# Gated DeltaNet scan: chunk matrices that do not need the state are formed in the tile preparation

## The chip, the cores and the metric

One Trainium2 chip, all 8 NeuronCores, the same program on each with its own data. The time is device microseconds of the slowest core, from one launch. There is no exchange between the cores.

## The reference, cut to what matters

One layer of a hybrid backbone: norm and adaLN modulation, one input projection, two groups of heads (gated DeltaNet and mLSTM, each scanned forward and backward), an output projection, and an FFN of width 8192. Model width 2048. The change concerns the DeltaNet group: 8 heads, key and value width 128, chunks of 64 tokens.

```python
def gated_delta_chunked(q, k, v, g, beta, s0):
    ...
    decay = jnp.exp(jnp.where(incl, gc[..., :, None] - gc[..., None, :], -jnp.inf))
    kb = kc * bc[..., None]
    lower = jnp.where(strict, jnp.einsum('bnhik,bnhjk->bnhij', kb, kc) * decay, 0.0)
    a_mat = lower + jnp.eye(CHUNK, dtype=lower.dtype)
    rhs = jnp.concatenate([vc * bc[..., None], kb * jnp.exp(gc)[..., None]], axis=-1)
    sol = lax.linalg.triangular_solve(a_mat, rhs, left_side=True, lower=True, unit_diagonal=True)
    u, w = sol[..., :dv], sol[..., dv:]
    attn = jnp.einsum('bnhik,bnhjk->bnhij', qc, kc) * decay
    qg = qc * jnp.exp(gc)[..., None]
    kd = kc * jnp.exp(g_last[..., None] - gc)[..., None]
    def step(s, xs):
        qg_i, kd_i, u_i, w_i, attn_i, gl_i = xs
        v_new = u_i - jnp.einsum('bhck,bhkv->bhcv', w_i, s)
        o = jnp.einsum('bhck,bhkv->bhcv', qg_i, s) + jnp.einsum('bhij,bhjv->bhiv', attn_i, v_new)
        s = s * jnp.exp(gl_i)[..., None, None] + jnp.einsum('bhck,bhcv->bhkv', kd_i, v_new)
        return s, o
```

Put into the two lines below it, `v_new` gives o = (qg - attn w) s + attn u and s' = (exp(gl) - kd^T w) s + kd^T u: the brackets do not need the state s.

## The kernel before, in words

Each core holds 1024 tokens in 8 tiles of 128 tokens, two chunks of 64 in each, and four slots of 256 tokens. The stages follow one another: norm and adaLN columns; the input projection's gates; the 8 DeltaNet heads; the 4 mLSTM heads; output projection and FFN in two halves of 512 tokens.

For a DeltaNet head, Python generators write out the order of the instructions, and each engine takes its own in that order. A `yield` ends a step. `a_prologue` (L757) is the background for the next head: four projections of 128 columns with their weight loads on POOL's queue (`proj_gen`, L746), convolution and SiLU, norms, and 16 transposes, 86 steps. `a_pre` (L811) prepares one tile in one direction: loads `bc` on SP's queue, Gram products, mask adds on VectorE, exponentials on ScalarE, the products `M`, `L`, `R`, `qg` on POOL, then the inverse of the triangular matrix by squaring (k = 1 to 6: `P`, `Q`, `R` in fp32, TensorE then copies), and at last u and w. `a_scan` (L898) carries the state of one direction over a tile's two chunks.

`run_multi` (L943) works in rounds. A round takes one step of each foreground generator, then one of each background generator, then one of the next head's prologue. It ends when the foreground is done. In pass s the foreground is the scan of tile s in both directions and the preparation of tile s+1, and the background the preparation of tile s+2. The starting part gives tile 0 eight steps alone and then the rest beside tile 1's first steps. After the 8 passes the head's end follows: four adaLN blocks (`mod_block`) and the sum of both directions, its norm and its gate.

Waits come from a tracker (`_track`, L117). A `SubTile` (L35) shares the reader and writer lists of its bank, so a PSUM bank counts as one tile: a product that writes anywhere in it waits for all copies out of it that stand before, a reader waits for the last product written to it, and readers on two engines wait for each other in order. The preparation's 12 regions (`PRE_PS`, L707), one third of `PSS` and the adaLN columns lie in four banks; each direction's scan has one bank (`SCAN_PS`, L708), in which `wsp`, `ops_` and `kvp` lie side by side.

Of the kernel before, what the change touches and what calls it, by code (L numbers as in the profile page):

```python
# [5 lines left out]
F32 = mybir.dt.float32  # L6
BF16 = mybir.dt.bfloat16
# [233 lines left out]
NTILE = 8  # L241
# [50 lines left out]
def build(stage=99):  # L292
# [48 lines left out]
    def tt(eng, out, a, b, op, r, w):  # L341
        return fw.op(eng, lambda e: e.tensor_tensor(out, a, b, op), r=r, w=w)  # L342
# [6 lines left out]
    def stt(eng, out, a, s, b, op0, op1, r, w):  # L349
        return fw.op(eng, lambda e: e.scalar_tensor_tensor(out, a, s, b, op0, op1), r=r, w=w)  # L350

    def cp(eng, out, in_, r, w):
        if eng == 'act':
            return fw.op('act', lambda e: e.activation(out, in_, AF.Copy), r=r, w=w)  # L354
        return fw.op(eng, lambda e: e.tensor_copy(out, in_), r=r, w=w)  # L355

    def mm(out, lhsT, rhs, start, stop, r, w):
        return fw.op('pe', lambda e: e.matmul(out, lhsT, rhs, start=start, stop=stop), r=r, w=w)  # L358
# [325 lines left out]
    KNBs = [fw.sbs("knb%d" % i, [128, NT], BF16) for i in range(2)]  # L684
    KTs = [fw.sbs("kt%d" % i, [128, NTILE, 128], BF16) for i in range(2)]
    VTs = [fw.sbs("vt%d" % i, [128, NTILE, 128], BF16) for i in range(2)]
    OO = [fw.sbs("oo%d" % i, [128, NTILE, 128], F32) for i in range(2)]
    OSS = fw.sbs("oss", [128, NTILE], F32)
    JNK = fw.sbs("jnk", [128, 128], BF16)
    UG = [RP(fw, "ug%d_" % i, [128, 128], F32, 4, scoped=True) for i in range(2)]  # L690
# [1 line left out]
    CH = [[RP(fw, "ch%d_%d_" % (i, j), [128, 128], F32, 8, scoped=True) for j in range(2)] for i in range(2)]  # L692
    KK = [RP(fw, "kk%d_" % i, [128, 128], F32, 1, scoped=True) for i in range(2)]
    QK = [RP(fw, "qk%d_" % i, [128, 128], F32, 1, scoped=True) for i in range(2)]
    UU = [RP(fw, "uu%d_" % i, [128, 128], F32, 3, scoped=True) for i in range(2)]
    TTB = [RP(fw, "ttb%d_" % i, [128, 128], BF16, 2, scoped=True) for i in range(2)]
    WT = [RP(fw, "wt%d_" % i, [128, 128], BF16, 3, scoped=True) for i in range(2)]
    ATT = [RP(fw, "att%d_" % i, [128, 128], BF16, 3, scoped=True) for i in range(2)]
    QG = [RP(fw, "qg%d_" % i, [128, 128], BF16, 3, scoped=True) for i in range(2)]
    KBG = [RP(fw, "kbg%d_" % i, [128, 128], BF16, 2, scoped=True) for i in range(2)]  # L700
    KD = [RP(fw, "kd%d_" % i, [128, 128], BF16, 3, scoped=True) for i in range(2)]
    VBt = [RP(fw, "vbt%d_" % i, [128, 128], BF16, 2, scoped=True) for i in range(2)]
    VN = [RP(fw, "vn%d_" % i, [128, 128], BF16, 2, scoped=True) for i in range(2)]
    SA = [fw.sbs("sa%d" % i, [128, 128], F32) for i in range(2)]
    SAb = [fw.sbs("sab%d" % i, [128, 128], BF16) for i in range(2)]

# [101 lines left out]
    for h in range(8):  # L808
        QN, KNB, KT, VT, GRAW = QNs[h % 2], KNBs[h % 2], KTs[h % 2], VTs[h % 2], GRAWs[h % 2]
        bg = [a_prologue(h + 1) if h + 1 < 8 else None]  # L810
        def a_pre(s, d):  # L811
# [75 lines left out]
            ups = DPS[0]  # L887
            mm(ups[:], ttb[:], vb[:], True, True, [ttb, vb], [ups])
            wps = DPS[1]
            mm(wps[:], kbg[:], ttb[:], True, True, [kbg, ttb], [wps])  # L890
            yield
            uu = UU[d].get()
            cp('act', uu[:], ups[:], [ups], [uu])
            wt = WT[d].get()
            cp('dve', wt[:], wps[:], [wps], [wt])
            pre_out[(s, d)] = (uu, wt, att, qg, kd)

        def a_scan(s, d):  # L898
            t = s if d == 0 else NTILE - 1 - s
            col = d * 8 + h  # L900
            uu, wt, att, qg, kd = pre_out.pop((s, d))
            S, Sb = SA[d], SAb[d]
            for ci in range(2):
                c = ci if d == 0 else 1 - ci
                po = c * 64
                first_in_slot = (t % 2 == 0 and c == 0) if d == 0 else (t % 2 == 1 and c == 1)
                last_in_slot = (t % 2 == 1 and c == 1) if d == 0 else (t % 2 == 0 and c == 0)
                if first_in_slot:
                    if s == 0:
                        fw.dma('sp', S[:], sdelta[d, h], w=[S])  # L910
                    else:
                        ts('dve', S[:], S[:], FLG[:, 0:1], None, ALU.mult, None, [S, FLG], [S])
                    cp('act', Sb[:], S[:], [S], [Sb])
                    yield
                wsp = SCAN_PS[d][0]
                mm(wsp[:], wt[:], Sb[:], True, True, [wt, Sb], [wsp])
                yield
                vn = VN[d].get()
                tt('dve', vn[po:po + 64, :], uu[po:po + 64, :], wsp[po:po + 64, :], ALU.subtract, [uu, wsp], [vn])
                yield  # L920
                ops_ = SCAN_PS[d][1]
                mm(ops_[:], qg[:], Sb[:], True, False, [qg, Sb], [ops_])
                mm(ops_[:], att[po:po + 64, :], vn[po:po + 64, :], False, True, [att, vn], [ops_])
                kvp = SCAN_PS[d][2]
                mm(kvp[:], kd[po:po + 64, :], vn[po:po + 64, :], True, True, [kd, vn], [kvp])
                yield
                cp('act', OO[d][po:po + 64, t, :], ops_[po:po + 64, :], [ops_], [OO[d]])
                stt('dve', Sb[:], S[:], EG[:, t, c, col:col + 1], kvp[:], ALU.mult, ALU.add, [S, EG, kvp], [Sb])
                stt('dve', S[:], S[:], EG[:, t, c, col:col + 1], kvp[:], ALU.mult, ALU.add, [S, EG, kvp], [S])
                if last_in_slot:  # L930
                    sg = STG.get()
                    cp('pool', sg[:, 0:128], S[:], [S], [sg])
                    fw.dma('sp', st_delta[slot_of(t), d, h], sg[:, 0:128], r=[sg])
                yield
# [385 lines left out]
```

How the kernel before makes its waits and increments, by code:

```python
        def run(e, eng):  # L188
            waited = {}
            for o in streams[e]:
                need = {}
                for d in o.deps:
                    k = id(d.sem)
                    if waited.get(k, (None, 0))[1] >= d.semval:
                        continue
                    if k not in need or need[k][1] < d.semval:
                        need[k] = (d.sem, d.semval)
                for k, (s, v) in need.items():
                    eng.wait_ge(s, v)
                    waited[k] = (s, v)
                ins = o.fn(eng)
                if self.debug:
                    try:
                        self.names[ins.ins.name] = o.tile
                    except Exception:
                        pass
                if o.needs_inc:
                    if o.is_dma:
                        ins.then_inc(o.sem, 16)
                    else:
                        ins.then_inc(o.sem, 1)
            if e == 'sp':
                for s, v in finals:
                    eng.wait_ge(s, v)
```

## Time and profile before

| | |
|---|---|
| timed runs, median of 2 | 4898.27 us (4876.57 to 4919.96) |
| the profiled execution's own time | 4851.72 us |
| span of its slowest core (core 0), first to last instruction | 4849.4 us |
| spans of the 8 cores | 4816.8 to 4849.4 us |
| mean granted TensorE clock, core 0 | 0.712 of 2.4 GHz |
| busy share: TensorE, VectorE, ScalarE, POOL | 59%, 30%, 26%, 23% |

Times in the rows are microseconds from the span's start, on core 0. In the trace the engines are PE (TensorE products), PEld (its weight loads), DVE (VectorE), ACT (ScalarE), POOL and SP. The tile names are the program's with the buffer numbers left out: `ch` is a matrix of the inverse, `ug` a masked exponent, `sa` the state and `sab` its bf16 copy, `oo` the scan's output, `pbank` one of the four shared PSUM banks, `pbig` another bank, here mostly a scan's or the projection's. A line number can be that of a helper, so tile names tell more. The heads' tile loops lie at 466 to 664 us for head 0, at 726 to 924 for head 1 and so on every 260 us; head 7, which has no next head to prepare, has its loop at 2269 to 2428.

### The profile page before, as it was taken

The numbers are of one execution on the slowest core, as the hardware profiler recorded it, in microseconds if no ns is written. First come the engines' busy times: TensorE is split into PE (matmuls) and PEld (weight loads), VectorE is DVE, ScalarE is ACT, GpSimd is POOL, SyncE is SP. The second block draws the span as 40 slices with busy tenths as digits, with TensorE's granted clock in tenths as the row PEclk, the third lists the DMA queues.
The fourth block names the chain that finished last, engine by engine and source line by source line (L and its number), as shares of the span: only waits on it lengthen the run. The fifth ranks groups of instructions, "written<-read, shape, count | busy, mean of one in ns | idle before, by whom it ended". The sixth has DMA issues, their size and how long they took to land.

```text
span 4849.4 us, 51296 instructions; the slowest of 8 cores (4816.8 to 4849.4 us)
## 1 busy us (share of the span) xinstructions
PE 2851.7 (59%) x12393; PEld 1454.8 (30%) x12393; DVE 1448.2 (30%) x4842; ACT 1279.0 (26%) x3652; POOL 1097.9 (23%) x1733
## 2 busy tenths in 40 slices
PE   2445646454555546463555466547778855677885
PEld 1332323333333323242421122113333322233332
DVE  1023525344443535252513433231110033211002
ACT  4022424243433434252314443221100011210001
POOL 0302212222222222222121101202222311222230
PEclk9656656565666666565576566768989977898896
DMA  3903232312323141413052223538989944688883
GB/s 99 122 2 33 25 43 28 49 24 38 38 28 41 21 53 22 55 22 46 13 64 32 26 25 35 72 55 101 108 99 109 116 89 75 85 107 104 104 104 70
DMA packets 592763, 288.26 MB, mean 59 GB/s; under 512 B 147567, under 2 KB 589114, under 8 KB 589402
## 3 DMA queue, kind: packets, MB, share of 16 engines
q0 software_dynamic: 528144, 231.37, 41.1%
q1 hardware_dynamic: 64330, 53.62, 4.4%
q14 instruction: 179, 1.47, 0.2%
q8 instruction: 110, 1.80, 0.2%
HBM read 499.28 MB, written 16.92 MB: 106 GB/s over the span
## 4 chain that ended last, share of the span: by engine, by line
PE 37%; DMA 22%; DVE 12%; ACT 10%; issue 10%; POOL 7%; DVEq 1%; ACTq 0%; SPq 0%; POOLq 0%
PE pbig L358 27%; DMA wb<-w 10%; PE pbank L358 7%; DMA wb<-w_ada 6%; POOL wb L156 5%; PE pbank L361 3%; DMA wb<-w_in 2%; ACT ug L339 2%; DVE sab L350 1%; DMA bc<-scr_fm 1%; DVE ch L342 1%; ACT jnk L339 1%; DVE ug L342 1%; DVEq L199 1%; DVE ch L355 1%
## 5 line engine op out<-in xcount | busy, mean ns | idle before, releaser
L156 POOL DMA_DIRECT2D wb<-w x512 | 380.4, 758 | 1064.1 <-PE pbig L358 1048.5
L358 PE MATMUL pbig<-h,wb 128*128 128x512 bf16 x2048 | 499.1, 409 | 173.5 <-DMA wb<-w 138.5
L358 PE MATMUL pbig<-hT,wb 128*128 128x512 bf16 x1792 | 508.3, 439 | 95.9 <-DMA wb<-w_in 80.4
L358 PE MATMUL pbank<-ch,ch 128*128 128x128 f32 x1792 | 409.1, 379 | 239.8 <-DVE ch L355 81.3
L358 PE MATMUL pbig<-rt,wb 128*128 128x512 bf16 x2048 | 492.7, 405 | 89.3 <-DMA wb<-w 89.2
L358 PEld LDWEIGHTS pbank<-ch,ch 128*128 128x128 f32 x1792 | 357.6, 281 | 303.2 <-issue 297.0
L358 PEld LDWEIGHTS pbig<-h,wb 128*128 128x128 bf16 x2048 | 210.1, 104 | 462.6 <-issue 259.4
L342 POOL TENSOR_TENSOR ch<-kk,ug 128x128 fp32r<-128x128 f32 x256 | 135.2, 547 | 868.0 <-ACT ug L339 409.9
L358 PEld LDWEIGHTS pbig<-rt,wb 128*128 128x128 bf16 x2048 | 209.1, 103 | 370.7 <-issue 164.9
L358 PE MATMUL pbig<-wb,sT 128*1 128x256 bf16 x768 | 153.9, 385 | 280.8 <-DMA wb<-w_ada 280.5
L358 PEld LDWEIGHTS pbig<-hT,wb 128*128 128x128 bf16 x1792 | 180.7, 109 | 324.5 <-issue 192.7
L354 ACT ACTIVATE ch<-pbank 128x128 fp32r<-128x128 f32 x640 | 163.1, 276 | 409.0 <-PE pbank L358 205.2
L342 DVE TENSOR_TENSOR rt<-rl 128x512 bf16<-128x512 f32 x128 | 88.6, 692 | 555.7 <-ACT rl L339 555.7
L339 ACT ACTIVATE sqt<-pbig 128x512 bf16<-128x512 f32 x64 | 38.2, 597 | 780.8 <-DVE ft L355 604.0
L339 ACT ACTIVATE rl<-pbig 128x512 f32<-128x512 f32 x128 | 76.4, 597 | 564.1 <-PE pbig L358 564.1
L156 POOL DMA_DIRECT2D wb<-w_ada x192 | 143.2, 766 | 351.4 <-PE pbig L358 322.0
L156 POOL DMA_DIRECT2D wb<-w_in x224 | 168.5, 769 | 152.3 <-PE pbig L358 147.8
L355 DVE COPY ft<-pbig 128x512 f32<-128x512 f32 x32 | 22.1, 692 | 597.7 <-PE pbig L358 596.1
L342 DVE TENSOR_TENSOR ch<-ch,pbank 128x128 fp32r<-128x128 f32 x512 | 139.6, 282 | 154.3 <-PE pbank L358 125.4
L358 PEld LDWEIGHTS pbig<-wb,sT 128*1 128x1 bf16 x768 | 84.8, 113 | 335.4 <-issue 285.7
L355 DVE CAST ch<-pbank 128x128 fp32r<-128x128 f32 x512 | 140.8, 282 | 51.4 <-PE pbank L358 50.6
L354 ACT ACTIVATE rowt<-pbig 1x256 f32<-1x256 f32 x48 | 17.9, 373 | 471.6 <-PE pbig L358 471.6
(227 smaller groups left out, 4084.6 us busy)
## 6 DMA issues: line engine op xcount, KB each, us to landing
wb<-w POOLq DMA_DIRECT2D x512, 256.0 KB, 6.7
wb<-w_ada POOLq DMA_DIRECT2D x192, 256.0 KB, 7.6
wb<-w_in POOLq DMA_DIRECT2D x224, 128.0 KB, 3.9
bc<-scr_fm SPq DMA_DIRECT2D x256, 64.0 KB, 4.3
wb<-w_out POOLq DMA_DIRECT2D x64, 256.0 KB, 6.4
xs<-xin SPq DMA_DIRECT2D x8, 1024.0 KB, 5.4
xy<-xin SPq DMA_DIRECT2D x8, 1024.0 KB, 4.8
y<-xy SPq DMA_DIRECT2D x8, 1024.0 KB, 4.1
```

The source lines that it names most:

```text
L156: o = Op(q, lambda e: e.dma_start(out=out, in_=in_, **kw), is_dma=True)
L199: eng.wait_ge(s, v)
L339: return fw.op('act', lambda e: e.activation(out, in_, func, **kw), r=r, w=w)
L342: return fw.op(eng, lambda e: e.tensor_tensor(out, a, b, op), r=r, w=w)
L350: return fw.op(eng, lambda e: e.scalar_tensor_tensor(out, a, s, b, op0, op1), r=r, w=w)
L354: return fw.op('act', lambda e: e.activation(out, in_, AF.Copy), r=r, w=w)
L355: return fw.op(eng, lambda e: e.tensor_copy(out, in_), r=r, w=w)
L358: return fw.op('pe', lambda e: e.matmul(out, lhsT, rhs, start=start, stop=stop), r=r, w=w)
L361: return fw.op('pe', lambda e: e.transpose(out, in_, ident), r=r, w=w)
```

## The change

In `a_pre`, w is formed with tokens on the partitions (the two operands of its product change places) and copied as `wb_`. Two steps for each chunk follow: the products p1 = w^T kd and p2 = w^T attn over the chunk's 64 rows, then ScalarE copies -p1 to `nk` and VectorE forms `ct` = qg - p2. In `a_scan`, the product with `wt` and the subtraction `vn` go. The state's increment is kd^T u + nk^T S and the output is attn u + ct^T S, four products in one step; the state updates now stand ahead of the output's copy. `uu` and the second `OO` become bf16, `WT` and `QG` get two buffers instead of three, `NKT` and `CTT` six each. An `a_pre` has 22 yields instead of 17, an `a_scan` 4 (5 at a slot's start) instead of 8 (9).

```diff
-    OO = [fw.sbs("oo%d" % i, [128, NTILE, 128], F32) for i in range(2)]
+    OO = [fw.sbs("oo0", [128, NTILE, 128], F32), fw.sbs("oo1", [128, NTILE, 128], BF16)]
...
-    UU = [RP(fw, "uu%d_" % i, [128, 128], F32, 3, scoped=True) for i in range(2)]
+    UU = [RP(fw, "uu%d_" % i, [128, 128], BF16, 3, scoped=True) for i in range(2)]
+    NKT = [RP(fw, "nkt%d_" % i, [128, 128], BF16, 6, scoped=True) for i in range(2)]
+    CTT = [RP(fw, "ctt%d_" % i, [128, 128], BF16, 6, scoped=True) for i in range(2)]
...
-    WT = [RP(fw, "wt%d_" % i, [128, 128], BF16, 3, scoped=True) for i in range(2)]
+    WT = [RP(fw, "wt%d_" % i, [128, 128], BF16, 2, scoped=True) for i in range(2)]
...
-    QG = [RP(fw, "qg%d_" % i, [128, 128], BF16, 3, scoped=True) for i in range(2)]
+    QG = [RP(fw, "qg%d_" % i, [128, 128], BF16, 2, scoped=True) for i in range(2)]
...
-    VN = [RP(fw, "vn%d_" % i, [128, 128], BF16, 2, scoped=True) for i in range(2)]
...
             wps = DPS[1]
-            mm(wps[:], kbg[:], ttb[:], True, True, [kbg, ttb], [wps])
+            mm(wps[:], ttb[:], kbg[:], True, True, [kbg, ttb], [wps])
             yield
             uu = UU[d].get()
             cp('act', uu[:], ups[:], [ups], [uu])
-            wt = WT[d].get()
-            cp('dve', wt[:], wps[:], [wps], [wt])
-            pre_out[(s, d)] = (uu, wt, att, qg, kd)
+            wb_ = WT[d].get()
+            cp('dve', wb_[:], wps[:], [wps], [wb_])
+            yield
+            nk, ct = [None, None], [None, None]
+            for c in range(2):
+                po = c * 64
+                p1, p2 = DPS[0], DPS[1]
+                mm(p1[:], wb_[po:po + 64, :], kd[po:po + 64, :], True, True, [wb_, kd], [p1])
+                mm(p2[:], wb_[po:po + 64, :], att[po:po + 64, :], True, True, [wb_, att], [p2])
+                yield
+                nk[c] = NKT[d].get()
+                act(nk[c][:], p1[:], AF.Copy, [p1], [nk[c]], scale=-1.0)
+                ct[c] = CTT[d].get()
+                tt('dve', ct[c][:], qg[:], p2[:], ALU.subtract, [qg, p2], [ct[c]])
+                yield
+            pre_out[(s, d)] = (uu, att, kd, nk, ct)
...
-                wsp = SCAN_PS[d][0]
-                mm(wsp[:], wt[:], Sb[:], True, True, [wt, Sb], [wsp])
+                kvp = SCAN_PS[d][2]
+                mm(kvp[:], kd[po:po + 64, :], uu[po:po + 64, :], True, False, [kd, uu], [kvp])
+                mm(kvp[:], nk[c][:], Sb[:], False, True, [nk[c], Sb], [kvp])
+                ops_ = SCAN_PS[d][1]
+                mm(ops_[:], att[po:po + 64, :], uu[po:po + 64, :], True, False, [att, uu], [ops_])
+                mm(ops_[:], ct[c][:], Sb[:], False, True, [ct[c], Sb], [ops_])
                 yield
-                vn = VN[d].get()
-                tt('dve', vn[po:po + 64, :], uu[po:po + 64, :], wsp[po:po + 64, :], ALU.subtract, [uu, wsp], [vn])
-                yield
-                ops_ = SCAN_PS[d][1]
-                mm(ops_[:], qg[:], Sb[:], True, False, [qg, Sb], [ops_])
-                mm(ops_[:], att[po:po + 64, :], vn[po:po + 64, :], False, True, [att, vn], [ops_])
-                kvp = SCAN_PS[d][2]
-                mm(kvp[:], kd[po:po + 64, :], vn[po:po + 64, :], True, True, [kd, vn], [kvp])
-                yield
-                cp('act', OO[d][po:po + 64, t, :], ops_[po:po + 64, :], [ops_], [OO[d]])
                 stt('dve', Sb[:], S[:], EG[:, t, c, col:col + 1], kvp[:], ALU.mult, ALU.add, [S, EG, kvp], [Sb])
                 stt('dve', S[:], S[:], EG[:, t, c, col:col + 1], kvp[:], ALU.mult, ALU.add, [S, EG, kvp], [S])
+                cp('act', OO[d][po:po + 64, t, :], ops_[po:po + 64, :], [ops_], [OO[d]])
```

## Rows read from the trace of the kernel before

**Rows 1.** Busy time by stretch: microseconds, then busy us of each engine, granted clock, DMA.

```profile
core 0: us, PE busy (x) PEld busy (x) DVE busy (x) ACT busy (x) POOL busy (x), PEclk, DMA share, GB/s
466.00:664.00 198.00, 121.61 (x560) 76.44 (x560) 104.78 (x378) 89.75 (x279) 48.83 (x90) 0.63 0.17 22
...
745.00:757.00 12.00, 11.69 (x62) 7.12 (x60) 4.54 (x20) 4.46 (x17) 1.54 (x4) 0.86 0.13 21
2269.00:2428.00 159.00, 89.96 (x417) 67.86 (x417) 91.83 (x360) 64.84 (x248) 29.45 (x71) 0.50 0.06 13
```

**Rows 2.** The chain that ended last, shares of the whole span by engine.

```profile
PE 37%; DMA 22%; DVE 12%; ACT 10%; issue 10%; POOL 7%; DVEq 1%; ACTq 0%; SPq 0%; POOLq 0%
```

**Rows 3.** Groups at 460 to 2480 us: busy us, mean ns | idle before, releasers.

```profile
L358 PE MATMUL pbig<-hT,wb 128*128 128x512 bf16 x896 | 297.4, 478 | 69.4 <-DMA wb<-w_in 69.0
...
L350 DVE SCALAR_TENSOR_TENSOR sab<-sa,eg,pbig 128x128 bf16<-128x128 f32 x256 | 87.9, 343 | 127.1 <-ACT oo L354 116.8 <-PE pbank L358 6.9 <-PE pbig L358 2.6
L342 DVE TENSOR_TENSOR ug<-bc,cf 128x128 f32<-128x128 f32 x384 | 87.8, 293 | 17.8 <-DMA bc<-scr_fm 17.2
...
L342 DVE TENSOR_TENSOR vn<-uu,pbig 64x128 bf16<-64x128 f32 x256 | 72.6, 283 | 6.8 <-PE pbig L358 0.7 <-issue 0.2
...
L358 PE MATMUL pbig<-sab,qg 128*128 128x128 bf16 x256 | 69.0, 269 | 50.5 <-DVE vn L342 50.5
...
L358 PE MATMUL pbig<-sab,wt 128*128 128x128 bf16 x256 | 54.4, 276 | 132.5 <-DVE sab L350 107.9 <-DVE ch L342 11.3 <-DVE sa L350 8.3
...
L354 ACT ACTIVATE uu<-pbank 128x128 f32<-128x128 f32 x128 | 31.4, 270 | 72.5 <-PE pbank L358 71.4
```

**Rows 4.** POOL's timeline in head 7: start us, us, what, count [idle before, releaser].

```profile
2300.86 0.98 POOL L342 TENSOR_TENSOR ch<-kk,ug 128x128 fp32r<-128x128 f32 x2 [14.55 <-PE pbank L358]
...
2336.86 0.88 POOL L342 TENSOR_TENSOR ch<-kk,ug 128x128 fp32r<-128x128 f32 x2 [8.93 <-ACT ug L339]
...
2377.31 0.88 POOL L342 TENSOR_TENSOR ch<-kk,ug 128x128 fp32r<-128x128 f32 x2 [8.33 <-ACT ug L339]
```

**Rows 5.** TensorE's timeline in head 7: its start, then one later row.

```profile
2278.30 1.51 PE L358 MATMUL pbank<-ch,ch 128*128 128x128 f32 x6 [1.01 <-DVE ch L355]
...
2286.62 1.94 PE L358 MATMUL pbank<-ch,ch 128*128 128x128 f32 x8 [2.96 <-DVE ch L355]
2289.86 1.94 PE L358 MATMUL pbank<-ch,ch 128*128 128x128 f32 x8 [1.30 <-DVE ch L355]
2292.72 0.26 PE L358 MATMUL pbank<-vbt,ttb 128*128 128x128 bf16 x1 [0.92 <-DVE ch L355]
...
2293.24 1.52 PE L358 MATMUL pbank<-ch,ch 128*128 128x128 f32 x6
2296.23 1.51 PE L358 MATMUL pbank<-ch,ch 128*128 128x128 f32 x6 [1.47 <-DVE ch L355]
...
2351.05 1.52 PE L358 MATMUL pbank<-ch,ch 128*128 128x128 f32 x6 [3.13 <-DVE wt L355]
```

**Rows 6.** VectorE's timeline in the later half of head 7.

```profile
2398.25 1.29 DVE L342 TENSOR_TENSOR ug<-bc,cf 128x128 f32<-128x128 f32 x6
...
2402.31 0.35 DVE L350 SCALAR_TENSOR_TENSOR sab<-sa,eg,pbig 128x128 bf16<-128x128 f32 x1 [1.99 <-ACT oo L354]
...
2403.74 0.48 DVE L342 TENSOR_TENSOR ch<-ch,pbank 128x128 fp32r<-128x128 f32 x2
...
2410.27 0.47 DVE L346 TENSOR_SCALAR sa<-sa,flg 128x128 f32<-128x128 f32 x2
...
2427.58 0.35 DVE L350 SCALAR_TENSOR_TENSOR sa<-sa,eg,pbig 128x128 f32<-128x128 f32 x1
```

**Rows 7.** ScalarE's timeline in head 7, the exponentials of one tile and what follows.

```profile
2398.63 0.99 ACT L339 ACTIVATE ug<-ug,ds 128x128 f32<-128x128 f32 x3 [0.52 <-DVE ug L342]
...
2401.96 0.55 ACT L354 ACTIVATE oo<-pbig 64x128 f32<-64x128 f32 x2
```

**Rows 8.** Instructions on the output tile `oo`: count, ns min/median/max, first and last start.

```profile
L342 POOL TENSOR_TENSOR oo<-oo x64: 453/455/502, 700.9 to 2468.2; 128x128 f32<-128x128 f32 x64
```

**Rows 9.** TensorE's timeline in head 1, six fp32 products.

```profile
834.14 0.86 PE L358 MATMUL pbank<-ch,ch 128*128 128x128 f32 x6
```

More of the change, by code:

```diff
@@ L900, in a_scan @@
             col = d * 8 + h
-            uu, wt, att, qg, kd = pre_out.pop((s, d))
+            uu, att, kd, nk, ct = pre_out.pop((s, d))
             S, Sb = SA[d], SAb[d]
```

## Prediction

> **What bounds the kernel now.** I read the table of busy time by stage first: one DeltaNet head takes 198 us in its tile loop [rows 1], and there are eight in turn. In the loop the busiest engine, TensorE, is at 61%, VectorE at 53%, ScalarE at 45%: nobody is full, so it is bound by what the engines wait for, in their order. Over the whole span the chain that ended last gives TensorE 37%, DMA 22%, VectorE 12%, ScalarE 10%, and 10% to mere issue [rows 2]. The reader should see there that no line of the scan has a large share of its own. The grouped idle times then say what the scan waits for: the state update `sab` waits 116.8 us for the ScalarE copy `oo` that stands ahead of it, the products with `wt` wait 107.9 us for `sab`, those with `qg` 50.5 us for `vn` [rows 3]. Those are sums over 256 chunks and 8 heads, on engines that often have nothing else due, so they bound a gain and are not one.
>
> What decides is the order written out by the generators. A round gives one step to each generator, every engine takes its instructions in that order, and the tracker counts a PSUM bank as one tile. A tile's preparation `a_pre` has 18 steps before and 23 after; a pass over a tile's two chunks, `a_scan`, has 9 or 10 before and 5 or 6 after. A preparation spreads over two passes, so the loop's passes last 10, 9, 10, 9, ... rounds before (the scan sets them), and 8, 15, 8, 15, 8, 15, 8, 5 after (the preparation sets them, 8 + 15 = 23). With the starting part a head has 94 rounds before and 105 after. So the change takes rounds from a chain that no longer decides and adds them to the one that does. The question is what a round costs.
>
> Head 7 has no background prologue and is the place to read that: 159 us at a granted clock of 0.50, the 1.2 GHz level [rows 1]. Its tiles come at 2300.9, 2336.9 and 2377.3 us at every second tile [rows 4]: two tiles (19 rounds) take 36.0 and 40.5 us, about 2 us a round.
>
> **The change part by part**, per head, on head 7's rows.
>
> *Work.* Per tile and direction four products are added in `a_pre`. The scan keeps four per chunk (two lose their wait for `vn`, the `wt` one is traded for another). That is 64 products more per head; like products take 269 to 276 ns [rows 3], and four in a row are started within 0.5 us (2292.72 to 2293.24 [rows 5]), so some 0.13 us each, 8 us spread over 105 rounds. VectorE trades 32 `vn` (283 ns) for 32 `ct`, a like subtraction from PSUM: nothing. ScalarE gains 32 `nk`, priced as `uu` at 270 ns: 8.6 us, at 45% busy beside VectorE's `ct`. The bf16 outputs of `uu` and of the second `OO` leave the same element counts; I price them at nothing; if the eight adds on POOL that read both `OO`, 455 ns each [rows 8], took double, it would be 4 us a head, since ScalarE waits for each. The smaller buffer counts bind nobody, since each old user is finished two tiles earlier.
>
> *Start.* Before any scan, tile 0 finishes beside the first steps of tile 1. Steps 9 to 18 take TensorE from 2278.30 to 2296.23, with product steps 3.2, 2.9 and 3.5 us apart at the end [rows 5]. Five more rounds mean two more such pairs, one with four new bf16 products beside six fp32 ones (like the last, 3.5) and one with fewer (3.1): +6.6 us.
>
> *Three pairs of passes.* Before: from 2296.23 to the flag multiply of tile 6 at 2410.27 [rows 5, 6], 114.0 us, 38.0 a pair. After, long pass (15 rounds): without a scan, five rounds of the same kind (2278.30 to 2286.62) take 8.3 us [rows 5]; the scan adds four state updates on VectorE ahead of the mask adds (four take 1.4 us [rows 6]) and two `oo` copies on ScalarE behind the exponentials (0.55 [rows 7]): 10.2. The ten rounds that follow, now without a scan, are the 3.2 + 2.9 + 3.5 of the rows and again 3.5 + 3.1: 16.2. Sum 26.4. Short pass (8 rounds): last sum of the inverse 0.8, the two Gram products and copies 1.5, adds 1.3, state updates 1.4, copies 0.7, exponentials 3.3 (2398.63 to 2401.96 [rows 7]): 9.0. The second chunk's updates stand behind `att`, which waits for the exponentials, then `oo` and `nk`: 1.9. Then two product-and-copy pairs, 2.3 each, before the long pass begins: 15.5. A pair is 41.9, +3.9 on 38.0, so +11.7 for three. The bounds are the fastest pair of before, 36.0, and 23 rounds at the slowest pair's 40.5/19 = 2.13: 49.0. I take 41.9, since its longer half comes from rows of the same steps.
>
> *End.* Tiles 6 and 7 take 2410.27 to 2427.9, 17.6 us [rows 6]. After, tile 6's pass is about 7.0 (0.8 + products 0.9 + updates 1.4, twice, with copies between, then the last `nk`), and tile 7's two chunks 2.1 each, a product group and four updates, with `vn` and one product step gone: 11.2, so -6.4. Here alone the shorter scan shows.
>
> *Waits moved.* `oo` now stands behind the two updates. The update no longer waits for ScalarE, but `oo` waits for the update, and the next chunk's products wait for `oo`, since the bank is one tile. What is queued behind it on ScalarE is the exponentials and the inverse's copies. The short pass pays 0.7 for that above. If the copy `nk` or `ct` is late, the first products of the following tile wait, because the new products fill all four shared banks; this wait exists now too, as 3.13 us behind `wt` [rows 5]. SP: `bc` loads are queued behind the state's store, which ends a slot. Today that comes at the end of a pass and the mask adds wait 17.2 us for `bc` in all, 2 a head [rows 3]; afterwards the scan ends by round 5 of a long pass, ten rounds earlier. POOL: the weight loads `w_in` of the next head are queued behind a tile's products `M`, `L`. TensorE waits 69.0 us for them in 7 heads [rows 3], 9.9 a head for four loads; of the later three, two will be asked for in rounds where POOL has long been empty, so I count 5 us as freed, and the 2 for `bc`, in each of these heads. Ends: nothing, and 9.9 + 2.
>
> *Sum.* Head 7: 6.6 + 11.7 - 6.4 = +11.9. Heads 0 to 6: 11.9 - 7 = +4.9 each, 34. Together +46 us on the profiled execution's 4851.72 (span 4849.4): 4898, or +1.0%. The median of the two timed runs, 4898.27, is 0.96% above the profiled one; scaled alike this gives 4945. The adaLN blocks, mLSTM and FFN are untouched.
>
> **The rivals.** *The banks keep the new rounds long* (slower). The place is the short pass, where `nk` and `ct` hold all banks against the next tile's products. If its 15.5 becomes 19 (3.5 us, like the 3.13 behind `wt` [rows 5]) and the 7 us are not freed, each head is 11.9 + 10.5 = 22.4 longer: +179 us, 5031, scaled 5079. Past 12.2 us a head (2% over 8 heads) it decides; without the freed 7 us alone we are at 11.9. Against it: the short pass has few other products. *The scan's chain was the bound* (faster). If all of 116.8 + 50.5 [rows 3] is gained and only the start costs (8 x 6.6 = 53), it is -114: 4737, scaled 4783. Against it: preparations alone take 2278.30 to 2296.23 for ten rounds, 1.8 us each, no scan in them [rows 5]. *The clock rises* (no difference to tell). Where products were dense, the granted clock was 0.86 [rows 1], near the 2.4 GHz level, while head 7 stayed at 0.50; fp32 products of six take 0.86 us there instead of 1.51 [rows 5, 9]. If half of a head's 224 fp32 products, at 0.11 us each, get the higher level in the ten dense rounds, 7 heads gain 12 us each: -38 us net, 4814, scaled 4860. The Trainium skill ("TensorE: Matmul & The Clock Gate", Part 1) says that the clock is throttled by default and that activity releases it; by that rule the denser rounds would give this third time, and head 7, whose dense starting rounds stayed at 0.50 with the rest [rows 1], speaks against counting on it.
>
> **How the numbers follow.** Measuring this kernel tells some 2% from no change. Forecast 0.46; banks 0.33; scan's bound 0.10; clock 0.11, of which 0.02 reach faster. So faster 0.12, within 2% 0.55, slower 0.33. The likeliest case alone spans 4860 to 4995. With the pair's bounds (36.0 and 49.0 would be -6 and +33 a head before what is freed) and the rivals, 4825 to 5085 leaves out 2 in 10.
>
> **What would show it.** Right: 8/15 alternation, tiles' first POOL products of a head some 15 and 27 us apart in head 7 in turn; that head's loop 171 us instead of 159; start longer by 6 to 7, the end after the last tile pair shorter by 6; no `sab` wait for `oo`, but products waiting for it; `bc` and `w_in` waits mostly gone. Wrong: short passes under 13 us or over 18, the long pass's late rounds under 1.3 us each, or a granted clock in the loop far from 0.63.

## The result and the profile after

The changed kernel takes 4976.17 us (median of 11 runs, 4945.51 to 5044.19) against 4867.18 for the kernel before beside it (10 runs): a ratio of 1.0228, 95% interval 1.0194 to 1.0261. The profiled execution took 4971.41 us instead of 4851.72, so +119.7 us; the prediction's sum was +46. The ratios here and below leave out executions in which a die, or both, ran at a lower clock; one profile, that of the order of `oo` alone, comes from such an execution, but the clock in its loops is as before (0.50 in head 7, 0.64 in the others).

For this comparison I use one more measure, worked out from POOL's timeline on all eight cores: a head's loop is the time from its first product `ch<-kk,ug` (tile 0's M) to its last state copy `stg`. Medians of the cores (heads 0 to 6 averaged), before and after:

| | heads 0 to 6 | head 7 | 8 loops | from head 7's loop to the end |
|---|---|---|---|---|
| before | 190.4 | 155.9 | 1489 | 2414.6 |
| after | 210.7 | 171.1 | 1646 | 2363.2 |

The loops became 157 us longer, 20.3 each in heads 0 to 6 and 15.2 in head 7. Head 7's loop is nearly the same on all cores (155.6 to 156.1 us before, 170.7 to 171.6 after), so one profile of a version shows differences of 2 us there. The stages behind them, which the change does not touch, were 51 us shorter in this profile; of that more below.

The page after, busy time of the span and the chain that ended last, by engine [rows 2]:

```profile
PE 2988.3 (60%) x12905; PEld 1525.5 (31%) x12905; DVE 1462.9 (29%) x4842; ACT 1324.5 (27%) x3908; POOL 1075.8 (22%) x1733
...
PE 41%; DMA 19%; DVE 12%; issue 11%; ACT 10%; POOL 6%; DVEq 1%; ACTq 0%; POOLq 0%; SPq 0%
```

Stretches (columns as in [rows 1]): the loop of head 3 before (core 0), then the loops of head 3 and of head 7 after (core 5).

```profile
1249.70:1436.30 186.60, 115.17 (x560) 72.49 (x560) 104.98 (x377) 89.24 (x278) 48.86 (x91) 0.66 0.17 23
...
1310.40:1522.00 211.60, 134.96 (x624) 82.89 (x624) 106.89 (x377) 94.64 (x309) 46.74 (x90) 0.62 0.15 20
2407.30:2579.00 171.70, 103.87 (x476) 74.81 (x476) 89.36 (x352) 70.77 (x277) 29.37 (x72) 0.50 0.05 13
```

Head 3's loop held 560 products; 64 came, as counted. TensorE is busy for 64% of it, 62% before, so nobody is full. The products of the inverse before (460 to 2480 us), which [rows 3] leave out:

```profile
L358 PE MATMUL pbank<-ch,ch 128*128 128x128 f32 x1792 | 409.1, 379 | 239.8 <-DVE ch L355 81.3 <-ACT ch L354 46.9 <-DVE wt L355 43.5
```

The groups after, 460 to 2620 us, which answer to these and to [rows 3]:

```profile
L358 PE MATMUL pbank<-ch,ch 128*128 128x128 f32 x1792 | 423.5, 388 | 303.5 <-DVE ctt L342 125.3 <-DVE ch L355 85.8 <-DVE ch L342 33.9
L358 PE MATMUL pbig<-hT,wb 128*128 128x512 bf16 x896 | 304.2, 491 | 55.3 <-DMA wb<-w_in 55.3
...
L358 PE MATMUL pbig<-uu,kd 64*128 64x128 bf16 x256 | 67.3, 263 | 47.3 <-ACT oo L354 42.2 <-DVE sab L350 4.9
...
L350 DVE SCALAR_TENSOR_TENSOR sab<-sa,eg,pbig 128x128 bf16<-128x128 f32 x256 | 87.2, 341 | 24.0 <-PE pbig L358 21.3
L342 DVE TENSOR_TENSOR ug<-bc,cf 128x128 f32<-128x128 f32 x384 | 86.7, 293 | 0.0
L354 ACT ACTIVATE oo<-pbig 64x128 f32<-64x128 f32 (+1 forms) x256 | 69.6, 272 | 258.4 <-DVE sa L350 216.6 <-PE pbank L358 29.4 <-PE pbig L358 10.1
L342 DVE TENSOR_TENSOR ctt<-qg,pbank 128x128 bf16<-128x128 bf16 x256 | 63.1, 282 | 66.5 <-PE pbank L358 65.5 <-issue 0.2
L339 ACT ACTIVATE nkt<-pbank 128x128 bf16<-128x128 f32 x256 | 61.5, 272 | 86.0 <-PE pbank L358 45.3 <-DVE vt L355 35.6 <-DVE ch L355 3.5
```

Read them in pairs with [rows 3]. `sab` waited 116.8 us for `oo`; now `oo` waits 216.6 for the update. The mask adds `ug` waited 17.2 for `bc`; now nothing. The projections waited 69.0 for `w_in`; now 55.3. The largest of the new waits is on TensorE: the inverse's fp32 products wait 125.3 us for `ctt`, 15.7 a head. It is not all extra. Before, the same products waited 43.5 us for the copy `wt`, which was then the last one out of these banks; their idle time grew from 239.8 to 303.5, 8.0 us a head.

TensorE's timeline in head 7 shows a short pass (8 rounds) from 2437.59, then the long one from 2454.04 [rows 5]:

```profile
2437.59 0.66 PE L358 MATMUL pbank<-ch,ch 128*128 128x128 f32 x2 [1.21 <-ACT sab L354]
...
2444.07 0.31 PE L358 MATMUL pbank<-att,wt 64*128 64x128 bf16 x1
2448.07 1.44 PE L358 MATMUL pbank<-ch,ch 128*128 128x128 f32 x4 [3.69 <-DVE ctt L342]
...
2450.98 1.54 PE L358 MATMUL pbank<-ch,ch 128*128 128x128 f32 x6 [0.93 <-DVE ctt L342]
...
2454.04 1.52 PE L358 MATMUL pbank<-ch,ch 128*128 128x128 f32 x6
...
2464.77 1.94 PE L358 MATMUL pbank<-ch,ch 128*128 128x128 f32 x8 [3.50 <-DVE ch L355]
...
2480.45 0.66 PE L358 MATMUL pbank<-ch,ch 128*128 128x128 f32 x2 [1.21 <-DVE ch L342]
```

The short pass takes 16.45 us and the long one 26.41. The first products of the next tile's inverse stand 3.69 us behind `ctt`. VectorE in that stretch shows why:

```profile
2445.70 0.61 DVE L342 TENSOR_TENSOR att<-qk,ug 128x128 bf16<-128x128 f32 x1 [1.06 <-ACT ug L339]
2446.24 0.34 DVE L350 SCALAR_TENSOR_TENSOR sab<-sa,eg,pbig 128x128 bf16<-128x128 f32 x1
...
2447.65 0.48 DVE L342 TENSOR_TENSOR ctt<-qg,pbank 128x128 bf16<-128x128 bf16 x2
```

`ctt` is queued behind the second chunk's four updates, and those behind `att`, which waits for the exponentials. All that time the four shared banks hold p1 and p2, and the program's tracker, which counts a bank as one tile, lets no other product write there before they are copied.

### The profile page after: what moved, and what is told of

It is laid out like the page before. It is cut to its first block, busy times and chain, and to the rows that moved or that the text cites. A ratio compares the mean times of both kernels' runs of the same rounds, so it can differ in the third digit from the quotient of the medians.

```text
span 4969.9 us, 52851 instructions; the slowest of 8 cores (4908.0 to 4969.9 us)
## 1 busy us (share of the span) xinstructions
PE 2988.3 (60%) x12905; PEld 1525.5 (31%) x12905; DVE 1462.9 (29%) x4842; ACT 1324.5 (27%) x3908; POOL 1075.8 (22%) x1733
## 4 chain that ended last, share of the span: by engine, by line
PE 41%; DMA 19%; DVE 12%; issue 11%; ACT 10%; POOL 6%; DVEq 1%; ACTq 0%; POOLq 0%; SPq 0%
PE pbig L358 29%; DMA wb<-w 9%; PE pbank L358 9%; DMA wb<-w_ada 5%; POOL wb L156 4%; PE pbank L361 3%; DMA wb<-w_in 2%; ACT ug L339 1%; DVE sab L350 1%; DVE sa L350 1%; ACT jnk L339 1%; DVE ug L342 1%; DVE ch L355 1%; DVE ch L342 1%; DVEq L199 1%
## 5 line engine op out<-in xcount | busy, mean ns | idle before, releaser
L358 PE MATMUL pbank<-ch,ch 128*128 128x128 f32 x1792 | 423.5, 388 | 303.5 <-DVE ctt L342 125.3
L342 POOL TENSOR_TENSOR ch<-kk,ug 128x128 fp32r<-128x128 f32 x256 | 113.1, 460 | 629.6 <-ACT ug L339 540.8
L354 ACT ACTIVATE ch<-pbank 128x128 fp32r<-128x128 f32 x640 | 149.3, 275 | 282.2 <-PE pbank L358 167.6
L355 POOL COPY stg<-sa 128x128 f32<-128x128 f32 x64 | 18.7, 292 | 626.9 <-DVE sa L350 617.1
```

## The experiments

All loops below are medians of eight cores, as in the table; times are ratios to the kernel before, run beside each. Where there is only one execution of a version, its loops alone are used. The stages behind head 7 took 2363 to 2415 us in runs that share their code (at a clock of 0.78 to 0.80), so between two versions the loops tell more than the times: those 52 us are 1% of the time.

**Rounds without work.**

```diff
-                mm(p1[:], wb_[po:po + 64, :], kd[po:po + 64, :], ...)
-                mm(p2[:], wb_[po:po + 64, :], att[po:po + 64, :], ...)
                 yield
-                nk[c] = NKT[d].get()
...
+                nk[c], ct[c] = qg, qg
                 yield
```

`QG` has three buffers here and in 'Products without copies', since the scan reads `qg` there.

> The changed kernel with its five new steps kept but empty: the four products p1, p2 and the copies nk, ct are left out, and the scan multiplies the state by qg in place of nk and ct (so the state's and output's state terms are not computed as in the reference). Same 105 rounds a head. Theory 'rounds' (mine: what costs is that a head has more rounds, each a meeting of all engines in order): head 7's loop, from the first POOL product of tile 0 to the last state copy, stays at 165 us or more (155.9 before, 171.1 after, medians of 8 cores), heads 0 to 6 at 204 or more on average (190.4 before, 210.7 after), time some 4940 to 4970. Rival 'work' (the added products and copies, which hold the shared banks, are the cost): head 7 at 160 or less, heads 0 to 6 at 195 or less, time within 0.6% of before.

Measured: head 7 155.5, heads 0 to 6 196.5; 1.0081 (1.0038 to 1.0124). Head 7 is back where it was before, with 11 more rounds: from tile 1 to tile 2, in the start, it takes 23.8 us instead of 17.9, and the rest is 6 us shorter. So my theory falls there: the rounds cost no more than the shorter scan gives back. Heads 0 to 6 lie between the two, 1.5 us above the rival's bound: there the rounds leave +6.1 of the +20.3. The work is the rest: 15.6 in head 7, 14.2 in the others.

**Work without rounds.**

```diff
             cp('dve', wb_[:], wps[:], [wps], [wb_])
-            yield
...
                 mm(p2[:], wb_[po:po + 64, :], att[po:po + 64, :], ...)
-                yield
...
                 tt('dve', ct[c][:], qg[:], p2[:], ALU.subtract, ...)
-                yield
```

> The changed kernel with all its work but without its new steps: the copies of u and w, the four products and the copies nk, ct stand in the one last step of the preparation, 18 steps as before the change, so a head has 85 rounds (94 before, 105 after). Theory 'rounds': head 7's loop falls to about 155 (85 rounds at 171.1/105 = 1.63 us is 138, and product, copy, product, copy in order within one step add about 2 us for each of 8 tiles), heads 0 to 6 to about 190, time at before or 0 to 1% below. Rival 'work': head 7 stays at 167 or more and heads 0 to 6 at 205 or more, since the products wait for the same banks and now block each other within a step; time as after or worse.

Measured: head 7 178.3, heads 0 to 6 206.8; 1.0295 (1.0248 to 1.0342). In head 7 85 rounds are 7.2 us slower than 105; in heads 0 to 6 they are 3.9 us faster each. The 8 loops together are 20 us shorter than after; that the time is longer even so goes with the stages behind them, 2411 us instead of 2363 in the profiles. Within one step the products wait for the copy of w and the second pair for the first one's copies, with everything of later steps behind them:

```profile
L358 PE MATMUL pbank<-kd,wt 64*128 64x128 bf16 x256 | 63.4, 248 | 147.1 <-DVE wt L355 82.0 <-ACT nkt L339 55.0 <-ACT uu L354 10.1
```

After, the same group idles 49.0 us. So in head 7 the yields that the change adds are needed by what it adds; beside a prologue the loops are shorter without them.

**Own banks for p1 and p2, in head 7.**

```diff
-                p1, p2 = DPS[0], DPS[1]
+                if h == 7:
+                    own = PN if d == 0 else PBIG.t[2]
+                    p1, p2 = SubTile(own, own[:, 0:128], "p1"), SubTile(own, own[:, 128:256], "p2")
+                else:
+                    p1, p2 = DPS[0], DPS[1]
```

> The changed kernel with one thing other, in head 7 alone, where no prologue uses them: the products p1 and p2 go to two PSUM banks of their own (one for each direction) instead of the four shared ones. Head 7's loop was 155.9 us before, 171.1 after, and 155.7 in the run with the new rounds but without the new work, so the work costs 15.4 us there. Theory 'banks': TensorE's fp32 products wait for nk and ct because those hold the shared banks (125.3 us in all after, 15.7 a head); then head 7's loop falls to 156 to 161. Rival 'TensorE time': 64 more products at 0.26 us are 16.6 us on a path that runs through TensorE; then head 7 stays at 167 to 172. Heads 0 to 6 as after.

Measured (one execution): head 7 160.5, heads 0 to 6 211.0. TensorE in head 7 (core 4): the start of the short pass, the place of the 3.69 us, the starts of the long pass and of the next short one.

```profile
2439.82 0.66 PE L358 MATMUL pbank<-ch,ch 128*128 128x128 f32 x2 [0.80 <-DVE ch L342]
...
2446.31 0.31 PE L358 MATMUL pbig<-att,wt 64*128 64x128 bf16 x1
2446.88 0.66 PE L358 MATMUL pbank<-ch,ch 128*128 128x128 f32 x2 [0.26 <-POOL ch L342]
...
2454.35 1.52 PE L358 MATMUL pbank<-ch,ch 128*128 128x128 f32 x6
...
2479.14 0.66 PE L358 MATMUL pbank<-ch,ch 128*128 128x128 f32 x2 [0.81 <-DVE ch L342]
```

The wait for `ctt` is gone and the tile's inverse starts as soon as POOL has made its operands. All instructions are still there; only the bank differs. So 10.6 of head 7's 15.6 us are bank waits. They do not lie in the short pass alone: this one takes 14.53 us instead of 16.45 and the long one 24.79 instead of 26.41, so each place where p1 and p2 are made and copied gives some back. This is the clearest of the runs. In heads 0 to 6, where the prologue uses those two banks, it was not tried.

**Products without copies.**

```diff
-                po = c * 64
+                po = 0
...
                 yield
-                nk[c] = NKT[d].get()
...
+                nk[c], ct[c] = qg, qg
                 yield
```

> The changed kernel with the four products p1, p2 kept but without the copies nk and ct: the scan multiplies the state by qg instead, and the products of both chunks use rows 0 to 63 (so the state terms of output and state are not the reference's). Theory 'banks': without the copies nobody waits for the banks, so head 7's loop is 155 to 160 and heads 0 to 6 are 196 to 201 (as in the run without the new work: 155.7 and 196.5). Rival 'TensorE time': head 7 at 167 or more, heads 0 to 6 at 206 or more.

Measured (one execution): head 7 159.4, heads 0 to 6 198.7. The 64 products cost 3.9 us in head 7 and 2.2 in the others, 0.03 to 0.06 us each, although one lasts 0.26. If the parts add up, that leaves about 1 us of head 7's 15.6 for the copies' own time. Rival 'TensorE time' falls. In heads 0 to 6 12.0 of the 14.2 us of work come with the copies; how much of that is bank waits isn't shown.

**One meeting instead of two.**

```diff
-    SCAN_PS = [[SubTile(PBIG.t[dd], PBIG.t[dd][:, j * 128:(j + 1) * 128], "pscan%d_%d" % (dd, j)) for j in range(3)]
+    SCAN_PS = [[SubTile(PBIG.t[dd], PBIG.t[dd][:, j * 128:(j + 1) * 128], "pscan%d_%d" % (dd, j)) for j in range(4)]
...
+            P12 = [(DPS[0], DPS[1]), (SCAN_PS[d][0], SCAN_PS[d][3])]
             for c in range(2):
-                p1, p2 = DPS[0], DPS[1]
+                p1, p2 = P12[c]
...
-                yield
+            yield
+            for c in range(2):
+                p1, p2 = P12[c]
                 nk[c] = NKT[d].get()
...
-                yield
```

> The changed kernel with all its work in 20 steps of preparation instead of 23: both chunks' four products stand in one step (those of the second chunk in the scan's bank, the first's in the shared banks), all four copies in the next. 93 rounds a head by the count of steps (94 before, 105 after), passes of 8 and 12. One product-and-copy meeting in place of two. Theory 'banks': half of the 15.4 us of waits stays, and nk and ct in the scan's bank add a wait to the scan; head 7 at 160 to 165, heads 0 to 6 at 197 to 204, time 0.5 to 1.5% above before. Rival 'TensorE time': the products' time is the same; head 7 at 165 or more, heads 0 to 6 at 204 or more, time 1.8% or more above before.

Measured: head 7 164.2, heads 0 to 6 200.1; 1.0138 (1.0085 to 1.0190). Within what 'banks' gave: with one of the two meetings 6.9 us of head 7 go. Twelve rounds go with it, so this run alone doesn't tell the two apart.

**The order of `oo` alone, in the kernel before.**

```diff
-                cp('act', OO[d][po:po + 64, t, :], ops_[po:po + 64, :], [ops_], [OO[d]])
                 stt('dve', Sb[:], S[:], EG[:, t, c, col:col + 1], kvp[:], ...)
                 stt('dve', S[:], S[:], EG[:, t, c, col:col + 1], kvp[:], ...)
+                cp('act', OO[d][po:po + 64, t, :], ops_[po:po + 64, :], [ops_], [OO[d]])
```

> The kernel before with one line moved: the output copy oo on ScalarE stands behind the two state updates, as in the changed kernel; nothing else. By the prediction's step the update loses its wait for oo (116.8 us in all) and the next products wait for oo instead, with the rounds unchanged: loops within 3 us a head of before, time within 0.5%. Rival 'the scan's chain was the bound': 7 to 15 us a head shorter, 55 to 117 us in all, 1.1 to 2.4% faster.

Measured: 0.9877 (0.9820 to 0.9934), head 7 150.6 instead of 155.9, heads 0 to 6 183.4 instead of 190.4. This is the rival's side: about 60 us that I had priced at nothing.

```profile
L350 DVE SCALAR_TENSOR_TENSOR sab<-sa,eg,pbig 128x128 bf16<-128x128 f32 x256 | 86.9, 339 | 6.6 <-PE pbig L358 5.5
L358 PE MATMUL pbig<-sab,wt 128*128 128x128 bf16 x256 | 53.8, 274 | 102.9 <-ACT oo L354 75.0 <-DVE sa L350 22.9 <-DVE ttb L342 3.6
```

`sab` waits 6.6 us instead of 127.1 [rows 3]; its products wait 102.9 instead of 132.5. The wait moves, as predicted, but comes back smaller.

**The order of `oo` in the changed kernel.**

```diff
+                cp('act', OO[d][po:po + 64, t, :], ops_[po:po + 64, :], [ops_], [OO[d]])
                 stt('dve', Sb[:], S[:], EG[:, t, c, col:col + 1], kvp[:], ...)
                 stt('dve', S[:], S[:], EG[:, t, c, col:col + 1], kvp[:], ...)
-                cp('act', OO[d][po:po + 64, t, :], ops_[po:po + 64, :], [ops_], [OO[d]])
```

> The changed kernel with the output copy oo put back ahead of the two state updates. In the kernel before that order cost 7 us a head. Theory 'the preparation sets the passes' (the prediction's): now the scan is not the last in a pass, so the order is worth 0 to 2 us a head, head 7 at 171 to 173, heads 0 to 6 at 210 to 213, time as after. Rival 'the order is worth the same': 5 to 7 us a head more, head 7 at 176 to 178, heads 0 to 6 at 216 to 218, time 3.3% or more above before.

Measured: heads 0 to 6 210.7 (as after), head 7 174.8 (+3.7); 1.0316 (1.0281 to 1.0351). The loops give +4 us in all. By ratios it is 0.9% above the changed kernel, and 0.7% above the changed kernel run again (below), where the intervals overlap; in its profile the stages behind head 7 took 2399 us instead of 2363, which is most of that. In seven heads of eight the order is worth nothing here, so there the scan's wait for `oo` no longer matters.

**The prologue held back in the start.**

```diff
+                if hold[0] > 0:
+                    hold[0] -= 1
-                if bg[0] is not None:
+                elif bg[0] is not None:
                     try:
                         next(bg[0])
...
+        hold = [5]
         start_pre(0)
```

> The changed kernel, with the next head's prologue given no step in the first five rounds of the starting part of each head (the number of rounds that the change added there); all else as after. In heads 0 to 6 the stretch from tile 1's to tile 2's first POOL product went from 18.5 to 32.3 us, in head 7, which has no prologue, only from 17.9 to 25.8. Theory 'the start takes prologue work': that stretch falls to 26 to 28. If the prologue's work has a price wherever it stands, later tiles take it back and the loops of heads 0 to 6 stay at 208 to 213. Rival 'it is hidden later': loops of heads 0 to 6 fall by 5 to 7 us, 35 to 50 us in all, about 0.7 to 1.0% less time than after. Head 7 unchanged in both.

Measured: heads 0 to 6 216.0, head 7 171.5; 1.0392 (1.0350 to 1.0434). Neither theory: it is worse. The stretch from tile 1 to tile 2 stayed at 32.3, since a wait for weights now stands in it (5.50 us in head 3). The projections' row (core 4, 460 to 2660 us), and the longest of those waits in head 3 (core 0):

```profile
L358 PE MATMUL pbig<-hT,wb 128*128 128x512 bf16 x840 | 279.1, 476 | 142.9 <-DMA wb<-w_in 137.6 <-issue 4.5
...
1452.42 3.57 PE L358 MATMUL pbig<-hT,wb 128*128 128x512 bf16 x8 [10.03 <-DMA wb<-w_in]
```

POOL's timeline ahead of it:

```profile
1438.02 0.29 POOL L355 COPY stg<-sa 128x128 f32<-128x128 f32 x1 [20.45 <-DVE sa L350]
...
1441.92 0.45 POOL L342 TENSOR_TENSOR ch<-cf,ch 128x128 fp32r<-128x128 f32 x1
1442.32 3.04 POOL L156 DMA_DIRECT2D wb<-w_in  x4
```

POOL was empty for 20 us, but the load is queued behind the copies `stg` and a tile's products; it leaves at 1442.3 and TensorE has its weights at 1452.4. In all the `w_in` waits rose by 82 us, 11.8 a head, and the loops by 5.3: if the waits count in full, the hold itself gained 6.5. This called for the next two.

**Weight loads asked for earlier.**

```diff
-    def proj_gen(col0, evac):
-        wb, wv = load_w(w_in[:, col0:col0 + 128], 128)
+    ahead = []
+
+    def proj_gen(col0, evac, nxt=None):
+        wb, wv = ahead.pop(0)
...
             evac(pb, tb)
+            if tb == 1 and nxt is not None:
+                ahead.append(load_w(w_in[:, nxt:nxt + 128], 128))
             yield
...
+    def first_two(h):
+        for base in (0, 1024):
+            ahead.append(load_w(w_in[:, base + h * 128:base + h * 128 + 128], 128))
...
         bg = [a_prologue(h + 1) if h + 1 < 8 else None]
+        if h + 1 < 8:
+            first_two(h + 1)
```

> The changed kernel with the prologue's weight loads asked for earlier: the first two of a head ahead of its starting part, the third and fourth when the first and second projection are done; all steps and rounds as after. TensorE's waits for w_in, 69.0 us in all before and 55.3 after, should go to under 15. Theory 'the waits are on the path' (the prediction's: a freed microsecond of w_in shortens the loop by one): heads 0 to 6 from 210.6 to 203 to 206, 35 to 55 us in all, time 1.3 to 1.8% above before. Rival 'hidden': the same rounds are as long for other reasons (copies, the clock), loops of heads 0 to 6 within 3 us of 210.6. Head 7 unchanged at 171 in both.

Measured: heads 0 to 6 202.3, head 7 171.1; 1.0148 (1.0107 to 1.0188). Groups at 460 to 2580 us:

```profile
L358 PE MATMUL pbig<-hT,wb 128*128 128x512 bf16 x896 | 302.5, 488 | 0.9 <-ACT graw L339 0.8
```

55.3 us of waits, 7.9 a head, are gone, and the loops are 8.4 shorter (210.7 to 202.3): a freed microsecond of `w_in` counts in full.

**Both: early loads and the hold.** The two diffs above together.

> The changed kernel with the weight loads asked for earlier, as in the other run, and the prologue without a step in the first five rounds of the starting part. The same hold without the earlier loads made heads 0 to 6 5.4 us longer (216.0), while w_in waits rose from 55.3 to 137.6 us. Theory 'the prologue's own work costs the same wherever it stands, and the loss came from the loads': heads 0 to 6 within 2 us of the run with earlier loads alone. Rival 'rounds of the start are the wrong place for it': 4 us a head or more below that run.

Measured (one execution): heads 0 to 6 196.2, head 7 171.3; 6.1 a head below the run with early loads alone, like the hold's 6.5 above. The stretch from tile 1 to tile 2 is 25.8 us, as in head 7 (25.4). The rival holds: the prologue's work costs less elsewhere than in the start's rounds.

**The changed kernel again.**

> The changed kernel unaltered, again. In its profile what follows head 7's loop (mLSTM, output projection, FFN) took 2363 us at the median of the 8 cores, 2415 in the profile of before, and 2406 to 2441 in three runs that differ only in the DeltaNet heads. Theory 'that stretch varies from run to run and is not the change's': it takes 2390 to 2445 here, the loops stay at 171 and 211, and the time is 2.3 to 3.3% above before. Rival 'the changed kernel has shorter later stages': 2350 to 2375 again, and 2.0 to 2.5% above before.

Measured: head 7 171.2, heads 0 to 6 210.5; 1.0244 (1.0182 to 1.0305); 2371.8 us behind head 7. The stretch lies where the rival put it, the time within what both gave. Whether the shorter stages belong to the change isn't shown (below).

**The kernel before with both edits that gained.** The diffs of `oo` and of the early loads, without the change.

> The kernel before with two edits and without the change: the output copy oo behind the state updates (alone: heads 0 to 6 at 183.4 instead of 190.4, head 7 at 150.6 instead of 155.9, 1.2% faster) and the prologue's weight loads asked for earlier as in the other run. If freed w_in waits (69.0 us, 9.9 a head) count in full: heads 0 to 6 at 174 to 178, time 2.0 to 2.6% below before. If they are hidden: heads 0 to 6 at 181 to 185, 1.0 to 1.5% below before.

Measured: heads 0 to 6 177.2, head 7 150.1; 0.9806 (0.9778 to 0.9834), 4763.91 us. The loops lie where the freed waits count, the time just short of it. Against the order of `oo` alone heads 0 to 6 gained 6.2 us for 9.9 us of freed waits, so in this kernel a freed microsecond counts for some 0.6. This is the fastest of all versions run, 4% below the changed kernel.

## Why the prediction missed more than half of the loss

The direction was right and the time fell inside the range, but +46 us on the profile had become +119.7, and the loops alone gave +157. That the time lies within the span of the likeliest case (4860 to 4995) is in part luck: the loops' 157 us on 4867 would be 5024, and the 51 us that came off the later stages were in no sum.

*Head 7 was sized nearly right.* Its sum was +11.9, measured +15.2 by the loop. (That the 171 us it named agree with the table's 171.1 is chance: it counted from 2269 us, 3 us ahead of the POOL product at which the table's measure begins.) By the prediction's own marks: start +6.6, measured 24.35 us from 2413.24 to 2437.59 against 17.93 [rows 5], so +6.4. Long pass 26.4, measured 26.4. Short pass 15.5, measured 16.45, since each of the two product-and-copy pairs takes 3.0 instead of 2.3: a pair of passes is 42.9, not 41.9, and three give 3 us. End -6.4, measured 12.1 for 17.6, -5.5. Together that is +15.5. The predicted alternation of POOL's products, 15 and 27 apart, was the wrong mark (19.4 and 23.9): they stand inside the passes. The wait behind `ctt` was in the sum, as the 1.9 and the pairs; that it is most of what the work costs (10.6 of 15.6) came out only with the own banks.

*The step that failed:* "Heads 0 to 6: 11.9 - 7 = +4.9 each." They took +20.3. I had counted 2 us as freed for `bc` and 5 for `w_in`. `bc` is freed (17.2 to 0.0, 2.2 a head). Of `w_in` 2.0 a head are freed, not 5. TensorE's waits for weights in head 3, three before (core 0) and two after (core 5):

```profile
1260.20 3.57 PE L358 MATMUL pbig<-hT,wb 128*128 128x512 bf16 x8 [2.11 <-DMA wb<-w_in]
1289.21 1.86 PE L358 MATMUL pbig<-hT,wb 128*128 128x512 bf16 x4 [3.29 <-DMA wb<-w_in]
1325.48 3.45 PE L358 MATMUL pbig<-hT,wb 128*128 128x512 bf16 x8 [3.19 <-DMA wb<-w_in]
...
1321.16 3.57 PE L358 MATMUL pbig<-hT,wb 128*128 128x512 bf16 x8 [2.12 <-DMA wb<-w_in]
1388.35 1.87 PE L358 MATMUL pbig<-hT,wb 128*128 128x512 bf16 x4 [5.04 <-DMA wb<-w_in]
```

The mechanism was right: in the changed kernel early loads gave the full 7.9 back. What was wrong was the guess that a load asked for in an emptier round comes in time.

*And a cost was left out.* I took head 7's rounds, which have no prologue, and put the prologue's price at what it was. But the loops of heads 0 to 6 exceed head 7's by 39.6 us after, 34.5 before, and 41.0 in the run with rounds alone. The start's five new rounds take in the prologue's steps that used to lie in the first pass: from tile 1 to tile 2 heads 0 to 6 take 13.8 us more than before, head 7 only 7.9. POOL's first products of these two tiles in head 3, before and after:

```profile
1260.19 0.94 POOL L342 TENSOR_TENSOR ch<-kk,ug 128x128 fp32r<-128x128 f32 x2 [4.03 <-ACT ug L339]
1277.83 1.95 POOL L342 TENSOR_TENSOR ch<-kk,ug 128x128 fp32r<-128x128 f32 x2 [14.26 <-DVE ug L342]
...
1321.14 0.94 POOL L342 TENSOR_TENSOR ch<-kk,ug 128x128 fp32r<-128x128 f32 x2 [4.29 <-ACT ug L339]
1352.75 0.86 POOL L342 TENSOR_TENSOR ch<-kk,ug 128x128 fp32r<-128x128 f32 x2 [25.25 <-ACT ug L339]
```

Taking the prologue out of those rounds, with early loads, gave 6.1 a head. That this is the whole of the excess isn't shown.

*The rivals.* 'The banks keep the new rounds long' came nearest. It priced 22.4 a head and 179 us; the loops gave 15.2 to 20.3 and 157. That `nk` and `ct` in all the banks are most of what the work costs is shown by the own banks, in head 7; its place was too narrow, since the long pass gives back about as much as the short one. Its other condition, that the 7 us are not freed, came half true: by the waits 4.2 of them were freed. Its short pass of 19 us was too long. 'The scan's chain was the bound' had a part of truth that I excluded: with the old scan the order of `oo` alone is worth 1.2%, so a gain of that size was to be had from one line of the change. In the changed kernel that line is worth nothing in heads 0 to 6; that its own scan no longer sets the passes is the likely reason. 'The clock rises' did not happen: the granted clock of head 3's loop is 0.62 (0.66 before), and of head 7's still 0.50, the 1.2 GHz level [rows 1]. By the rule of the Trainium skill that the prediction named ("TensorE: Matmul & The Clock Gate", Part 1) denser rounds would have raised it; here 64 more products in a longer loop did not. The lower clock is a small part of the loss at most: the products of the inverse and of the projections took 14.4 and 6.8 us more in all (409.1 to 423.5, 297.4 to 304.2), 3 of the 20.3 a head. No run separates it.

*What stays open:* the stages behind head 7. They took 2363 and 2372 us in two profiles of the changed kernel, 2415 in that of before, and 2377 to 2411 in nine runs that differ from these only in the heads (2441 in the run with rounds alone and 2476 in that of the order of `oo` alone, whose clock there was 0.75 and 0.72, against 0.78 to 0.80); the run with own banks, which is the changed kernel but for head 7, took 2403. On the median core TensorE waited 179 and 186 us for the FFN's weights in the changed kernel and 212 before. These waits go with the length of the stretch only in part: 195 us at 2377 and 214 at 2406, but 183 at 2403 with own banks. All cores run the same program and draw their weights at nearly the same time, so how they stand to each other may matter, but this wasn't tried. Without these 40 to 50 us the change would cost 3.2%.

## What to carry to other kernels

When work is moved off a serial chain into a preparation, ask where its results wait to be copied, and who else needs that PSUM bank: in head 7 the products cost 4 us, the banks they held 11. Price a change of the order in a stretch that has the background work in it, with the queues of that work, and not in the clean stretch. And before a chain is rebuilt, try to reorder it: one moved line gave 1.2%, the rebuilt chain with the same line in it lost 2.3%.

## What was not expected of the hardware

Sixty-four products of 0.26 us each lengthened head 7 by 3.9 us, a quarter of their sum. In the run with the hold, a weight load stood in POOL's queue behind two copies of 0.29 us, for which POOL sat idle for 20.45 us; TensorE then waited 10.03 us for the weights. And packing the same work in 20 fewer rounds, 85 for 105, made head 7 7 us longer and every other head 3.9 us shorter.
